# Turning nine residual tiles on TensorE instead of VectorE, and the gate's sums on GpSimd, in a two-layer hybrid decoder trunk

**Trace summary.** One profiled execution on the slowest core, in us unless ns is written; L12 is line 12 of the kernel. 1 busy time (PEld: TensorE's weight loads), 2 busy tenths in 40 slices (PEclk: granted clock), 3 DMA queues, 4 the chain that ended last, 5 costly groups with the idle time before them and its releaser, 6 DMA issues.

```text
span 2345.3 us, 30101 instructions
## 1 busy us (share of the span) xinstructions
PE 2337.5 (100%) x10662; PEld 1940.0 (83%) x10662; DVE 1460.0 (62%) x1708; ACT 1070.4 (46%) x1243; POOL 143.4 (6%) x184
## 2 busy tenths in 40 slices
PE   9999999999999999999999999999999999999999
PEld 7888878888888888888888888888888888888887
DVE  4577558666666666666566565568666666665443
ACT  5544454444444444444444455445444444444333
POOL 2034110000000000000111110001000000000000
PEclk9999999999999999999999999999999999999999
DMA  6555545666666666655565565556666666666664
GB/s 212 171 165 155 153 147 187 205 190 194 190 195 192 193 195 190 195 193 195 176 195 176 164 216 163 160 172 195 199 190 196 192 193 196 189 193 201 204 200 144
DMA packets 229432, 435.63 MB, mean 186 GB/s; under 512 B 17524, under 2 KB 19672, under 8 KB 229224
## 3 DMA queue, kind: packets, MB, share of 16 engines
q1 hardware_dynamic: 224416, 430.49, 60.7%
q0 software_dynamic: 608, 3.69, 0.4%
q10 hardware_dynamic: 4328, 0.37, 0.1%
HBM read 432.38 MB, written 2.11 MB: 185 GB/s over the span
## 4 chain that ended last, share of the span: by engine, by line
PE 97%; DMA 1%; DVE 1%; ACT 1%; issue 0%; POOL 0%; SPq 0%; POOLq 0%; ACTq 0%; DVEq 0%
PE acc L343 31%; PE acc L345 31%; PE acc L344 31%; PE wk L465 1%; PE tp L310 1%; DMA raw<-in_fox_w_in_dram 1%; DVE w_lo L950 1%; PE wk L517 0%; ACT w_hi L581 0%; PE tp L527 0%; ACT act L619 0%; PE wk L439 0%; PE tp L399 0%; PE wk L544 0%; PE wk L543 0%
## 5 line engine op out<-in xcount | busy, mean ns | idle before, releaser
L950 DVE TENSOR_TENSOR w_lo<-raw,w_hi 128x1024 fp32r<-128x1024 f32 x816 | 1015.1, 1254 | 706.2 <-ACT w_hi L581 705.1
L581 ACT ACTIVATE w_hi<-raw 128x1024 fp32r<-128x1024 f32 x816 | 858.5, 1059 | 999.1 <-PE acc L345 957.2
L343 PE MATMUL acc<-w_hi,xt_hi 128*128 128x512 f32 x2304 | 903.7, 392 | 2.6 <-DVE w_lo L950 2.5
L345 PE MATMUL acc<-w_hi,xt_lo 128*128 128x512 f32 x2304 | 897.1, 389 | 0.0
L344 PE MATMUL acc<-w_lo,xt_hi 128*128 128x512 f32 x2304 | 896.6, 389 | 0.0
L343 PEld LDWEIGHTS acc<-w_hi,xt_hi 128*128 128x128 f32 x2304 | 432.5, 188 | 95.4 <-issue 3.7
L345 PEld LDWEIGHTS acc<-w_hi,xt_lo 128*128 128x128 f32 x2304 | 432.4, 188 | 90.6
L344 PEld LDWEIGHTS acc<-w_lo,xt_hi 128*128 128x128 f32 x2304 | 432.6, 188 | 89.4 <-issue 1.0
L344 PE MATMUL acc<-w_lo,ht_hi 128*128 128x512 f32 x704 | 273.9, 389 | 0.0
L345 PE MATMUL acc<-w_hi,ht_lo 128*128 128x512 f32 x704 | 273.9, 389 | 0.0
L343 PE MATMUL acc<-w_hi,ht_hi 128*128 128x512 f32 x704 | 273.9, 389 | 0.0
(11 more groups left out here) (180 smaller groups left out, 887.1 us busy)
## 6 DMA issues: line engine op xcount, KB each, us to landing
raw<-in_ffn_w_gate_dram SPq DMA_DIRECT2D x176, 512.0 KB, 4.3
raw<-in_ffn_w_up_dram SPq DMA_DIRECT2D x176, 512.0 KB, 4.3
raw<-in_ffn_w_down_dram SPq DMA_DIRECT2D x176, 512.0 KB, 4.5
raw<-in_fox_w_in_dram SPq DMA_DIRECT2D x128, 512.0 KB, 5.5
raw<-in_gla_w_in_dram SPq DMA_DIRECT2D x96, 512.0 KB, 4.2
raw<-in_gla_w_o_dram SPq DMA_DIRECT2D x32, 512.0 KB, 3.9
raw<-in_fox_w_o_dram SPq DMA_DIRECT2D x32, 512.0 KB, 4.0
xres<-in_x_dram SPq DMA_DIRECT2D x8, 256.0 KB, 6.7
```

The costliest lines, as they stand in the source:

```text
L343: pe.matmul(o, xh, wh, start=(k == 0), stop=False)
L345: last = pe.matmul(o, xl, wh, start=False, stop=(k == chunks * KC_CHUNK - 1))
L581: nc.scalar.activation(w_hi[:, slot, :], raw[:, slot, :], ACT.Copy).then_inc(hi_done, 1)
L950: nc.vector.tensor_tensor(w_lo[:, slot, :], raw[:, slot, :], w_hi[:, slot, :].bitcast(F32), ALU.subtract).then_inc(lo_done, 1)
```

**Starting point.**

- device time, median of 3: 2347.73 us (2347.08 to 2348.06)
- the profiled execution: 2347.08 us, span 2345.3 us, granted TensorE clock 1.00
- TensorE matmul, weight load busy: 2337.5 us (100%), 1940.0 us (83%)
- VectorE busy: 1460.0 us (62%)
- ScalarE busy: 1070.4 us (46%)
- GpSimd busy: 143.4 us (6%)
- chain that ended last: PE 97%; DMA 1%; DVE 1%; ACT 1%
- exchanges of 32x32 blocks on VectorE (L1010): 496, 216.3 us busy, 436 ns each

**Reference program.**

```python
def swiglu(h, w_gate, w_up, w_down):
    return (jax.nn.silu(h @ w_gate) * (h @ w_up)) @ w_down      # D_FF = 5632

def gla_mixer(h, w_in, w_g2, b_g2, o_gain, w_o):
    proj = h @ w_in
    q, k, v, r, g_lr = jnp.split(proj, [...])
    log_a = jax.nn.log_sigmoid((g_lr @ w_g2 + b_g2).astype(jnp.float32)) / GLA_GATE_TEMP
    ...
    bc = jnp.cumsum(chunks(la), axis=-2)
    ...
    return (o * jax.nn.silu(r)) @ w_o

for i in range(DEPTH):                                          # DEPTH = 2
    h = rms_norm(x, norm_mix[i])
    mix = gla_mixer(h, ...) if i % 2 == 0 else fox_mixer(h, ...)
    x = x + mix
    h = rms_norm(x, norm_ffn[i])
    x = x + swiglu(h, w_gate[i], w_up[i], w_down[i])
```

**Patch.** The nine tiles that VectorE exchanged (three after each output projection, three after the first down projection) are turned by TensorE: eight transposes of 128x128 into `tp` ahead of chunk 4 of the next tile. ScalarE and VectorE read them from `tp` after chunk 6's split, and TensorE waits for those reads ahead of its chunk 6. TensorE's output projection becomes a loop of two rounds of two tiles. The gate's sums leave VectorE: instead of one fused operation, one addition and a scan that subtracts the logarithms, VectorE does one simpler operation, GpSimd three subtractions over 128x2048, and the scan runs over one prepared operand. ScalarE's logarithm waits for VectorE's second operation instead of the first.

```diff
             def out_and_ffn(c_o, g_o, c_up, g_up, c_down, g_down):     # TensorE
-                for t in range(DT):
-                    tile(t % 2, Lin(c_o), t * CH, yt_hi, yt_lo, turn_n=Lin(g_o - 1) if t == 0 else None)
+                with pe.Fori(0, DT // 2) as i:
+                    for t in range(2):
+                        tile(t, Lin(c_o, 2 * CH, i), t * CH, yt_hi, yt_lo, turn_n=Lin(g_o - 1 + t, 2, i))
...
                 for t in range(DT):
                     tile(t % 2, Lin(c_down), t * HCH, ht_hi, ht_lo, HCH,
+                         turn_n=Lin(g_down - 1 + t) if t and g_down is not None else None,
                          ready=g_up + FT if t == 0 else None, rows_first=g_down is None and t == DT - 1)
...
-            def turn_x(n, gain, t, src=tp):                            # ScalarE
+            def turn_x(n, gain, t):
                 ac.wait_ge(turned, n + 1)
                 for kk in range(4):
                     k = 4 * t + kk
-                    last = nc.scalar.activation(xt_hi[:, k, :], src[:, kk, :], ACT.Copy,
+                    last = nc.scalar.activation(xt_hi[:, k, :], tp[:, kk, :], ACT.Copy,
                                                 scale=gcol[:, gain + k:gain + k + 1])
                 last.then_inc(tp_hi, 1)
...
                     tile(Lin(c_o), t * CH, first if t == 0 else lambda: squares(g_o + t - 1, norm, t - 1),
-                         first_turn if t == 0 else None,
-                         swapped_tile=(lambda: turn_x(g_o + t - 1, gain, t - 1, hraw)) if t else None)
+                         first_turn if t == 0 else lambda: turn_x(g_o + t - 1, gain, t - 1))
...
             def gate_ln():
-                ac.wait_ge(u_done, 1)
+                ac.wait_ge(u_done, 2)
                 nc.scalar.activation(dec[:, :, :], uu[:, :, :], ACT.Ln).then_inc(l_done, 1)
...
-                tile(Lin(c_o), 0, first, first_turn)                   # VectorE
-                for t in range(1, DT):
-                    tile(Lin(c_o), t * CH, lambda: add_o(t - 1), swaps=four_swaps(Lin(g_o + t - 1)),
-                         swapped_tile=lambda: turn_x(g_o + t - 1, gain, t - 1, hraw))
+                for t in range(DT):
+                    tile(Lin(c_o), t * CH, first if t == 0 else lambda: add_o(t - 1),
+                         first_turn if t == 0 else lambda: turn_x(g_o + t - 1, gain, t - 1))
...
-                             chunks=HCH, swaps=four_swaps(Lin(g_down + t - 1)),
-                             swapped_tile=lambda: turn_x(g_down + t - 1, GAIN_MIX1, t - 1, hraw))
+                             lambda: turn_x(g_down + t - 1, GAIN_MIX1, t - 1), chunks=HCH)
...
-                nc.vector.scalar_tensor_tensor(out=bT[:, :, :], in0=uu[:, :, :], scalar=1.0, in1=absz[:, :, :],
-                                               op0=ALU.subtract, op1=ALU.subtract).then_inc(u_done, 1)
-
-            def gate_rest():
-
-                ve.wait_ge(u_done, 2)
-                ve.wait_ge(z_min, 2)
-                nc.vector.tensor_tensor(minz[:, :, :], minz[:, :, :], bT[:, :, :], ALU.add).then_inc(la_done, 1)
+                nc.vector.tensor_scalar(bT[:, :, :], uu[:, :, :], 1.0, None, ALU.subtract).then_inc(u_done, 1)
 
             def running_sums():
 
                 ve.wait_ge(la_done, 1)
-                ve.wait_ge(l_done, 1)
+                ve.wait_ge(consts_made, 1)
                 for f in range(GF):
                     for b in range(TB):
                         s = slice(b * P, (b + 1) * P)
-                        last = nc.vector.tensor_tensor_scan(bT[:, f, s], minz[:, f, s], dec[:, f, s], 0.0,
-                                                            ALU.add, ALU.subtract)
+                        last = nc.vector.tensor_tensor_scan(bT[:, f, s], ones[:, 0:P], minz[:, f, s], 0.0,
+                                                            ALU.mult, ALU.add)
                 last.then_inc(b_done, 1)
...
+            po.wait_ge(u_done, 2)                                      # GpSimd
+            po.wait_ge(z_min, 2)
+
+            link(nc.gpsimd.tensor_tensor(absz[:, :, :], absz[:, :, :], bT[:, :, :], ALU.subtract))
+            link(nc.gpsimd.tensor_tensor(minz[:, :, :], minz[:, :, :], absz[:, :, :], ALU.subtract))
+            po.wait_ge(l_done, 1)
+            nc.gpsimd.tensor_tensor(minz[:, :, :], minz[:, :, :], dec[:, :, :], ALU.subtract).then_inc(la_done, 1)
```

More of the change, by code:

```diff
@@ L581, in hi, with tile @@
                 nc.scalar.activation(w_hi[:, slot, :], raw[:, slot, :], ACT.Copy).then_inc(hi_done, 1)
-            def tile(c, off, empty, turned_tile=None, mid=None, chunks=CH, after_8=None, swapped_tile=None):
+            def tile(c, off, empty, turned_tile=None, mid=None, chunks=CH, after_8=None):
                 for j in range(3):
@@ L595, in tile @@
                 hi(c, off + 7)
-                if swapped_tile is not None:
-                    swapped_tile()
                 if chunks > CH:
@@ L698, in out_and_ffn @@
                     else:
-                        tile(Lin(c_down), t * HCH, lambda: squares(g_down + t - 1, after, t - 1), chunks=HCH,
-                             swapped_tile=lambda: turn_x(g_down + t - 1, (GAIN_MIX0, 0, GAIN_MIX1, 0)[after], t - 1,
-                                                         hraw))
+                        tile(Lin(c_down), t * HCH, lambda: squares(g_down + t - 1, after, t - 1),
+                             lambda: turn_x(g_down + t - 1, (GAIN_MIX0, 0, GAIN_MIX1, 0)[after], t - 1), chunks=HCH)
             def load_narrow(dst, src, which):
@@ L951, in lo, with tile @@
                                         ALU.subtract).then_inc(lo_done, 1)
-            def tile(c, off, empty=None, turned_tile=None, mid=None, chunks=CH, late=None, swaps=None, after_8=None,
-                     swapped_tile=None):
+            def tile(c, off, empty=None, turned_tile=None, mid=None, chunks=CH, late=None, swaps=None, after_8=None):
                 for j in range(8):
@@ L987, in add_x, with turn_x @@
                                         ALU.add).then_inc(staged, 1)
-            def turn_x(n, gain, t, src=tp):
+            def turn_x(n, gain, t):
                 ve.wait_ge(tp_hi, n + 1)
@@ L994, in turn_x @@
                     last = nc.vector.scalar_tensor_tensor(
-                        out=xt_lo[:, k, :], in0=src[:, kk, :], scalar=gcol[:, gain + k:gain + k + 1],
+                        out=xt_lo[:, k, :], in0=tp[:, kk, :], scalar=gcol[:, gain + k:gain + k + 1],
                         in1=xt_hi[:, k, :].bitcast(F32), op0=ALU.mult, op1=ALU.subtract)
@@ L1046, in add_o @@
                     add_x(g_o + t, m + t if t else None, t % 2, c_o + (t + 1) * CH, t, saved + t)
-                def four_swaps(n):
-                    return lambda j: swap_h(n, 4 * (j - 3), 4) if 3 <= j < 7 else None
-                tile(Lin(c_o), 0, first, first_turn)
-                for t in range(1, DT):
-                    tile(Lin(c_o), t * CH, lambda: add_o(t - 1), swaps=four_swaps(Lin(g_o + t - 1)),
-                         swapped_tile=lambda: turn_x(g_o + t - 1, gain, t - 1, hraw))
+                for t in range(DT):
+                    tile(Lin(c_o), t * CH, first if t == 0 else lambda: add_o(t - 1),
+                         first_turn if t == 0 else lambda: turn_x(g_o + t - 1, gain, t - 1))
                 def hidden(i):
@@ L1077, in up_swaps, with down_swaps @@
                     return lambda j: swap_h(n, 10 + 2 * j, 2) if j < 3 else None
+                def down_swaps(n):
+                    return lambda j: swap_h(n, 4 * (j - 3), 4) if 3 <= j < 7 else None
                 tile(Lin(c_up), 2 * CH, lambda: hidden(Lin(0)), swaps=gate_swaps(Lin(g_up)))
@@ L1088, in out_and_ffn @@
                         n = Lin(g_up + FT - 1)
-                        tile(Lin(c_down), 0, lambda: hidden(Lin(FT - 1)), chunks=HCH, swaps=four_swaps(n),
+                        tile(Lin(c_down), 0, lambda: hidden(Lin(FT - 1)), chunks=HCH, swaps=down_swaps(n),
                              after_8=lambda: turn_h(n, Lin(FT - 1)))
@@ L1219, in _ @@
             jobs = {(0, 2): lambda: rstd_diagonal(0), (1, 1): narrow_T_read, (1, 2): lambda: z_read(0), (2, 1): lambda: z_read(1),
-                    (2, 2): gate_u, (3, 1): gate_rest}
+                    (2, 2): gate_u}
             slots = [(t, s) for t in range(2 * QT, 12) for s in (1, 2)]
```

**Forecast.** The prediction took TensorE to bound the kernel everywhere the change acts. It added 9 x 0.87 = 7.8 us for the turns and nothing else to 2347.7 us, giving 2355.6 us, with a range of 2353.6 to 2358.6 us.

**After the run.** Change in run time: +0.61%.

| | before | after |
|---|---|---|
| device time, median of 4 | 2347.49 us (2347.08 to 2348.06) | 2361.45 us (2360.7 to 2363.42) |
| span of the profiled execution | 2345.3 us | 2361.8 us |

The change made the kernel slower: the ratio is 1.0061, with a 95% interval of 1.0047 to 1.0077, or 14.0 us by the medians. The forecast had 2355.6 us and a range that ended at 2358.6 us. The profiled execution is one of the longer ones, 16.5 us above that of before by its span.

What follows compares the result with a forecast made beforehand.

Steps and rivals of the forecast that it cites:

- The bound and the turns: Output projections and first down projection: TensorE bounds the kernel, and nine added turns of 0.87 us lengthen its path by 7.8 us.
- What was taken off VectorE: At the nine tiles VectorE loses 7 us of exchanges each, 64 us in all, which nobody on TensorE waited for.
- the strongest way to be wrong: VectorE's exchanges cost TensorE all its 7.8 us of idle time, cancelling the turns at 2347.7 us; within 0.2%: chance 0.06.
- No wait at chunk 6: At the new turns VectorE's reads end 3.3 us after the turn, TensorE works 5.4 us on chunks 4 and 5: no wait.
- The gate's sums on GpSimd: Three GpSimd operations, some 18 us, should hide in 95 us of idle time before the sums are needed, within half a microsecond.
- room on the high side: The range reaches 2358.6 us to allow for waits of TensorE at chunk 6 or for late gate sums.

**Why the prediction failed.**

The forecast added 7.8 us for the turns and nothing for the gate's sums, and gave 2355.6 us; the kernel took 2361.45 us. The gate's sums were the larger part of the change: they cost 7.8 us.

**The bound and the turns: right, and nearly right in size.** The forecast took TensorE as the bound and nine turns on its path at 0.87 us, 7.8 us. In the trace they are 7.6 us: the first output projection went from 88.22 to 90.68 us, the second from 88.22 to 90.68 us, and the stretch with the first down projection from 719.00 to 721.72 us. A kernel with the turns alone took 2353.64 us, 6.3 us over the kernel before. The term was thus 1.5 us too high, which hid a part of the miss.

**What was taken off VectorE: right, it was worth nothing where it stood.** The forecast said that TensorE waited for none of VectorE's exchanges, and named as the strongest way to be wrong that they cost TensorE as much as the turns would. With the turns alone the kernel was 6.3 us slower, so they did not. 144 exchanges, 63 us of VectorE's work, went, and the tile times of TensorE fell nowhere in the projections that lost them.

**No wait at chunk 6: right for the nine new turns.** TensorE needs the turned tile read before its chunk 6, and the forecast added no wait for it. In the changed kernel VectorE's reads of the first newly turned tile end 3.3 us after the turn (379.71 + 1.66 = 381.37 us against 377.19 + 0.87 = 378.06 us), and with the turns alone TensorE has no wait in any output or down projection. (An old turn did wait at its chunk 6, beside the gate's sums: below.) The timeline of VectorE in the changed kernel:

```profile
379.71 1.66 DVE L989 SCALAR_TENSOR_TENSOR xt_lo<-tp,gcol,xt_hi 128x256 fp32r<-128x256 f32 x4 [2.83 <-ACT xt_hi L627]
```

**The gate's sums on GpSimd: wrong, and this is the step that failed.** The forecast said that some 18 us of GpSimd work in its 95 us of idle time "should hide", half a microsecond either way. The work is 16.4 us and its result is early: the scans start at 152.6 us, while the last subtraction ended at 114.7 us. But the forecast looked only at when the result is needed, and not at what VectorE does meanwhile. The three subtractions alone, put into the kernel before, made it 8.0 us slower (2355.38 against 2347.35 us). That is the main cause of the miss: 14.0 us in all, some 6.3 of them the turns and 7.8 us (2361.45 less 2353.64) the gate's sums, which the forecast had put at nothing. Its range had room on the high side for waits at chunk 6 of the new turns and for late sums; neither came, and what came was a third thing.

The mechanism, step by step:

1. VectorE's split reads two operands in the on-chip memory (`raw` and `w_hi`). While a GpSimd subtraction over 128x2048 ran, 5.5 us, a split took 5.6 us instead of 1.22 us, so it was held for some 4.4 us. This happened three times, once for each subtraction. With each subtraction cut into eight of 128x256 no split took over 1.78 us and the whole loss was gone (2353.62 us, the time of the turns alone). With 14.3 us of memsets at the same place, which read nothing, the splits stayed at their 1.2 us, and the kernel took 2347.66 against 2347.35 us. The Trainium skill says on its page "SBUF — State Buffer", section "Who interferes with whom", that a VectorE instruction with two inputs in SBUF contends with a GpSimd instruction that reads SBUF, not with one that only writes it, and that whoever issues first gets the shared port for the whole instruction while the other is blocked. These runs agree on reads and writes (5.6 us beside subtractions, 1.22 us beside memsets) and on the block of a whole instruction; on whose turn it is, one row below does not fit the order of issue.
2. TensorE works through a chunk in 2.7 us. There are four slots, but the lead at this place was shorter: TensorE was ready for the first long split's chunk 5.1 us after that split began, and 1.22 us of these it needs anyway, so 3.9 us could be absorbed. The first hold, 4.4 us, went just beyond it (0.61 us of wait); the next splits came every 5.6 us against a need of one every 2.7 us (2.50 and 3.13 us). The last of these waits ended 0.7 us after the split, with VectorE's read of the turned tile, which had to stand behind it. That is 6.2 us of waits in the profiled execution.
3. Near the end of the third wait the granted clock fell to 0.50, which is 1.2 GHz of 2.4 GHz. Over 110 to 128 us the clock missing from 1.00 is 6 x (0.02 + 0.50 + 0.05) = 3.4 us; TensorE's busy time, 2348.7 us against 2344.9 us with the turns alone, says 3.8 us. Waits and clock make 9.6 to 10.0 us, against the 9.9 us by which the span of the profiled execution exceeds that of the turns alone (2361.8 and 2351.9 us). The Trainium skill's page "TensorE: Matmul & The Clock Gate", section "What's actually happening", has the same two levels and says that TensorE's recent activity sets which one is granted; the trace agrees on the levels (0.50 and 1.00), and the drop came after waits of 0.61, 2.50 and most of the third. In a profiled execution with only the gate's sums moved, the drop came right behind the second wait (0.61 and 2.51 us), the low stretch was about 3.4 us, and the third wait was 1.53 us, so the price differs from one execution to the next.

The trace of the kernel before already held the warning, 50 us further on, where GpSimd's own 128x1024 subtractions run beside splits. They begin at 147.85, 158.56, 161.33 and 169.41 us and take 6.20, 2.81, 2.92 and 2.81 us. The splits beside them (timeline of VectorE, kernel before):

```profile
147.68 4.61 DVE L950 TENSOR_TENSOR w_lo<-raw,w_hi 128x1024 fp32r<-128x1024 f32 x4
...
158.40 8.06 DVE L950 TENSOR_TENSOR w_lo<-raw,w_hi 128x1024 fp32r<-128x1024 f32 x4
...
169.25 6.98 DVE L950 TENSOR_TENSOR w_lo<-raw,w_hi 128x1024 fp32r<-128x1024 f32 x3
```

From 158.40 us four splits took 8.06 us instead of 4.6 us, the longest of them 2.96 us: the same hold, short enough for TensorE's lead. With operations of twice the size, it would have given splits of some 5.5 us or more (an estimate, from twice the 2.8 us of a subtraction) against a need of one every 2.7 us. The forecast took the duration on GpSimd from these rows and did not look at their neighbour.

The first of these rows shows the other side. The subtraction of 147.85 us began 0.17 us after the first of four splits, and these four took their 1.2 us each; it was GpSimd that took 6.20 us, and it ended at 154.05 us, 1.8 us after the last split. The subtraction of 158.56 us ended just as long, 1.8 us, after the end of the one split that it had begun under. So here GpSimd seems to have been held by a whole batch, the later splits of which began after it. Of two instructions that read, one is held, and it is not always VectorE's. The forecast put the later rows' 2.9 us into its sum and gave no reason for the 6.20 us of the first.

**What stays open.** The turns alone cost 6.3 us and not 7.6 us. In the profiles 1.2 us come back at the start of the second mixer's value projection, where TensorE of the kernel before waits 0.9 us for a split that waited for a weight load. In the profiles of the three kernels that turn on TensorE that stretch is 151.0 to 151.2 us, in those of the three that exchange on VectorE 152.2 to 155.0 us. Why the loads come sooner there was not tried, and whether the exchanges taken off VectorE have a part in it is not shown. Open too is what decides whether GpSimd or VectorE is held: at the gate's sums three splits were held, one by each subtraction, and at 147.85 us four splits in a row went ahead.

**What to carry to other kernels.**

Work moved to an idle engine is free only if it also leaves its neighbours alone: list what GpSimd's new instructions run beside, and if VectorE does two-operand work there whose result is needed within one of those instructions, count each as a possible hold of its full length. Add up the holds that follow each other, and compare them with the lead that the engine that bounds the kernel has at that place in the trace (here it could absorb 3.9 us, though four slots of 2.7 us suggest more). If they are too long, cut the GpSimd instruction into pieces shorter than the slack per chunk (here 2.7 less 1.2 us); the same sums in pieces of 128x256 cost nothing. And what is put on the engine that bounds the kernel costs its length each time, however much it frees elsewhere: nine turns of 0.87 us bought 63 us of a VectorE that stood idle for 705 us before its splits.

**What the runs showed of the hardware that was not expected.**

- A 128x1024 two-operand subtraction on VectorE took 5.6 us instead of 1.22 us while GpSimd ran a 128x2048 two-operand subtraction of 5.5 us, 1.78 us at most beside one of 128x256, and 1.22 us beside memsets of 128x4096. The hold works both ways: a GpSimd piece of 128x256 took 0.74 us alone and 1.72 us beside a split, and the same three sums took GpSimd 28.7 us in pieces against 16.4 us whole.
- Which engine is held did not follow from the order in which the two began: a 128x1024 subtraction on GpSimd that began 0.17 us after the first of four back-to-back splits took 6.20 us, where others of its size took 2.8 to 3.0 us, and the four splits took 1.2 us each. At the gate's sums, with the same 0.17 us between them, the second split was the one held.
- Three waits of TensorE of 0.6, 2.5 and 3.1 us, spread over 12 us, went with about 7 us at half clock, which added half again to their price (3.4 us on 6.2 us). In another execution half clock came right after waits of 0.6 and 2.5 us, and lasted about 3.4 us.
